# A hybrid encoder layer on eight cores: SP issues the first weight chunks without waiting for an x tile

## The chip, the cores and the metric

The kernel runs on the 8 cores of one Trainium2 chip. Each core computes its own 256 of the 2048 rows of the output; no core talks to another. The metric is the device time of the slowest core in microseconds (us). Engines are named as in the profile: PE is TensorE, DVE is VectorE, ACT is ScalarE, POOL is GpSimd, SP is the engine that here only issues transfers.

## The reference

One layer, in float32, on x of 2048 x 1024:

```python
h = rms_norm(x, norm1_w);  z = h @ w_in          # q, k, v, r, low-rank gate; sliding-window q, k, v
o_gla = gla_mixer(...)                           # gated linear attention, 4 heads, a state carried over 64-row chunks
o_swa = swa_sink_mixer(...)                      # 8 query heads, 2 key heads, window 128, rotary on a quarter, sinks
x = x + concat([o_gla, o_swa]) @ w_out
x = x + conv_ffn(rms_norm(x, norm2_w), w_up, conv_w, conv_b, w_down)   # width-3 causal conv, SiLU gate
return rms_norm(x, final_norm_w)
```

## The kernel before

Each core computes its own rows, with a few rows of halo, and rebuilds the attention state that it needs from the rows before its own. For that it walks over NT = 14 tiles of 128 earlier rows (the prefix). Each tile comes twice, as columns (`x_cols`, for K's projection) and as rows (`x_rows`). Beside this walk it computes the projections of its own rows, `x_own`, in two halves own0 and own1. Every product is made from a high and a low part, so an operand is split once: ACT writes the high part, DVE the low part, and TensorE makes three matmuls of them.

**The stream.** All weights but K's come as 96 chunks of 128 x 1024 float32 (512 KB) through a few slots. `CHUNKS` is their order: sk, sv, sq0 to sq3, and so on. SP issues them one after the other (L442). The first four go to four free slots; each later one waits until the matmuls of the chunk that had its slot are done (`released`, L433). Chunk n is split by `split_weights`, L911 on ACT and L1206 on DVE. In the order tables it is called `w_n`.

**SP's queue at the start.** K's weights in four parts (`wkl`, L425), then the wait at L428 for the first row tile of x (`xr_load0`), then the stream.

**POOL's queue at the start.** It issues the other loads in the order of `ORDER["loads"]`: params, cols0, consts, own0, pos, rows0, own1, w2, window, masks, cols1, w_low, rows1. None of these waits for another load.

| load | KB | load | KB |
|---|---|---|---|
| params | 100.5 | own1 | 768 |
| cols0 | 512 | w2 | 50 |
| consts | 260.5 | window | 288 |
| own0 | 768 | masks | 512 |
| pos | 192 | cols1 | 512 |
| rows0 | 512 | w_low, rows1 | 200, 512 |

 In the profile, SP's transfers are on queue q1 and POOL's on q0; both run on the same 16 DMA engines.

**The order on the engines.** Each engine works through a list written by hand in `ORDER`, and does not overtake. The beginnings matter here:

```python
"pe":  Ka_0 Kb_0 rstd sk sv lowT_0 sq0 ...
"act": wkl0 wkl1 cols_0 wkl2 wkl3 h0 square0 square1 w2 w_0 h1 w_1 rows_0 w_2 rstd Kb_0 sk w_3 ...
"dve": wkln0 wkl0 ... wkl3 cols_0 h_lo0 rope w_0 h_lo1 w_1 rstd tables w_2 Kb_0 newton sv w_3 ...
```

`Ka_0` and `Kb_0` are K's projection of the first prefix tile (L538 to L540 on `a_ps`). `rstd` (L602) multiplies the squares of the own rows with ones: its first four matmuls need square0 (own0), the other four square1 (own1). `h0`, `h1` (L994) and `h_lo0`, `h_lo1` (L1311) are the scaled own rows in high and low parts. `rope` is the angle work on positions (L1295 to L1306). `sk`'s 24 matmuls (L538 to L540 on `own_ps`) need chunk 0 in both parts, and from the 13th on also h_lo1 (L616).

Of the kernel before, what the change touches and what calls it, by code (L numbers as in the profile page):

```python
# [164 lines left out]
def program(nc, t_in, out):  # L165
    sems = {}

    def sem(name):
        if name not in sems:
            sems[name] = nc.alloc_semaphore(name=name)  # L170
        return sems[name]
# [133 lines left out]
    def slot(n):  # L305

        return n % SLOTS if n < LATE else ring[(n - LATE) % len(ring)]

    def nth(n):

        return sum(slot(m) == slot(n) for m in range(n))
# [6 lines left out]
    onum, _ = sb("o_square", [P, GH, MIX], F32, at + 6 * D * 4)  # L318

    _, h2_hi, h2_lo = split_pair("h2", [P, KD, MIX], at)  # L320
    at += 2 * KD * MIX * 4
    x1sq, _ = sb("x1_square", [P, KD, MIX], F32, at)
# [58 lines left out]
    def all_freed(engine):  # L381

        return sem("freed_" + engine), sum(frees(x) == engine for x in steps)

    def released(n):

        name = CHUNKS[n]
        kind = name.rstrip("0123456789")
        if n < V_AGAIN:
            return filled(name)  # L390
        if n < LATE:
            return sem("S"), (n - V_AGAIN) // 2 + 1
        return sem({"out": "out_mm", "gate": "gate_mm", "up": "up_mm", "down": "down_mm"}[kind]), int(name[len(kind):]) + 1
# [22 lines left out]
    def all_of(*items):  # L416

        found = [freed_by(x) for x in items]
        return found[0][0], max(v for _, v in found)

    with nc.Block() as block:
        @block.sync
        def _(sp):
            for q in range(KD // 2):
                sp.dma_start(wkl_raw[:, 2 * q:2 * q + 2], t_in["wkl"].rearrange("p (k n) -> p k n", k=KD)  # L425
                             [:, 2 * q:2 * q + 2]).then_inc(sem(f"wkl_load{q}"), 16)

            sp.wait_ge(sem("xr_load0"), 16)  # L428
            for n in range(len(CHUNKS)):
                s = slot(n)  # L430
                if nth(n):

                    sp.wait_ge(*released(max(m for m in range(n) if slot(m) == s)))  # L433
                elif s == SLOTS:

                    sp.wait_ge(*all_freed("act"))
                    sp.wait_ge(*all_freed("dve"))
                elif s == SLOTS + early:

                    sp.wait_ge(sem("gla_o"), GH)  # L440
                    sp.wait_ge(sem("mix_lo"), 1)
                sp.dma_start(w_raws[s][:], t_in["stream"][n]).then_inc(sem(f"w_load{s}"), 16)  # L442
            sp.wait_ge(sem("fin1"), 1)
            sp.dma_start(out[P:2 * P, 384:], fin[1][:, 384:]).then_inc(sem("store"), 16)
            sp.wait_ge(sem("fin0"), 2)
            sp.dma_start(out[0:P, :], fin[0][:]).then_inc(sem("store"), 16)
            sp.wait_ge(sem("store"), 48)
# [1342 lines left out]
```

## Time and profile before

| | us |
|---|---|
| median of 3 runs | 466.77 |
| lowest, highest | 465.16, 467.38 |
| profiled execution, its time | 468.2 |
| its span on core 7, the slowest | 466.4 |
| spans of the cores | 457.6 to 466.4 |

| engine | busy us | share of the span |
|---|---|---|
| PE | 430.0 | 92% |
| PE weight load | 398.9 | 86% |
| DVE | 349.9 | 75% |
| ACT | 280.9 | 60% |
| POOL | 68.0 | 15% |

The span is the time from the first to the last instruction of a core. PE is the busiest engine over the whole, but these shares are means over stages. Of TensorE's idle time, 16.5 us are at the very start, before its first matmul, and 3.6 us stand before the first matmul that uses a streamed chunk. The DMA queues moved 71.44 MB in all, at a mean of 153 GB/s.

### The profile page before, as it was taken

To read this page: it belongs to the slowest core of one execution; us is meant where nothing else is said; L and a number is where in the kernel's file an instruction comes from. 1 tells how busy PE (TensorE), PEld (TensorE's weight loads), DVE (VectorE), ACT (ScalarE), POOL (GpSimd) and SP (SyncE) were. 2 spreads that over 40 slices of the span, in tenths; PEclk is the share of its full clock that TensorE was granted. 3 is DMA by queue.
4 is the path that set the end of the run, shared out by engine and by line. 5 is a ranking of instruction groups with operands and counts; after the bars stand their busy time and mean duration, and the time that the engine had idled before them with its cause. 6 is when DMAs were issued, how large, how long until landed. Compare 5 with 4: busy or idle time off the path is not lost.

```text
span 466.4 us, 8213 instructions; the slowest of 8 cores (457.6 to 466.4 us)
## 1 busy us (share of the span) xinstructions
PE 430.0 (92%) x3146; PEld 398.9 (86%) x3146; DVE 349.9 (75%) x622; ACT 280.9 (60%) x500; POOL 68.0 (15%) x108
## 2 busy tenths in 40 slices
PE   0569999999999898898999999999999999999993
PEld 0549999889999896796988999999999999999992
DVE  3659795788685888868674968978778788788764
ACT  2468646658864767568663766655555555556533
POOL 6001232331233325211000400000000000000000
PEclk9989999999999999969999999999999999999998
DMA  8973354445354332310464846566666666656102
GB/s 214 256 262 102 127 175 141 136 130 175 130 194 144 135 92 91 91 46 1 154 226 140 297 135 182 186 179 183 195 177 191 190 181 184 184 182 187 43 0 90
DMA packets 19846, 71.44 MB, mean 153 GB/s; under 512 B 2259, under 2 KB 2403, under 8 KB 19808
## 3 DMA queue, kind: packets, MB, share of 16 engines
q1 hardware_dynamic: 14688, 52.30, 35.9%
q0 software_dynamic: 4976, 18.42, 13.1%
q8 instruction: 25, 0.41, 0.3%
q10 hardware_dynamic: 144, 0.20, 0.1%
q14 instruction: 13, 0.11, 0.1%
HBM read 69.86 MB, written 1.05 MB: 152 GB/s over the span
## 4 chain that ended last, share of the span: by engine, by line
PE 71%; DMA 8%; DVE 7%; ACT 6%; issue 5%; POOL 2%; DVEq 0%; ACTq 0%; POOLq 0%
PE own_ps L538 8%; PE own_ps L540 8%; PE own_ps L539 8%; PE kx_ps L538 7%; PE kx_ps L540 6%; PE kx_ps L539 6%; DMA x_rows_raw<-in_x_rows 5%; PE r_ps L538 4%; PE r_ps L540 4%; PE r_ps L539 4%; PE a_ps L538 4%; PE a_ps L539 3%; PE a_ps L540 3%; DMA w_raw<-in_stream 2%; PE own_ps L685 1%
## 5 line engine op out<-in xcount | busy, mean ns | idle before, releaser
L1206 DVE TENSOR_TENSOR w_split<-w_raw,w_split 128x1024 fp32r<-128x1024 f32 x96 | 117.2, 1223 | 8.7 <-ACT w_split L911 8.5
L911 ACT ACTIVATE w_split<-w_raw 128x1024 fp32r<-128x1024 f32 x96 | 100.2, 1048 | 6.2 <-DMA w_raw<-in_stream 6.2
L538 PE MATMUL own_ps<-h_hi,w_split 128*128 128x258 f32 (+1 forms) x320 | 92.5, 289 | 3.6 <-DVE w_split L1206 3.6
L540 PE MATMUL own_ps<-h_hi,w_split 128*128 128x258 f32 (+1 forms) x320 | 91.9, 287 | 0.0
L539 PE MATMUL own_ps<-h_lo,w_split 128*128 128x258 f32 (+1 forms) x320 | 91.7, 287 | 0.0
L538 PEld LDWEIGHTS own_ps<-h_hi,w_split 128*128 128x128 f32 x320 | 60.9, 190 | 5.3 <-DVE w_split L1206 4.3
L539 PEld LDWEIGHTS own_ps<-h_lo,w_split 128*128 128x128 f32 x320 | 61.0, 191 | 0.5
L540 PEld LDWEIGHTS own_ps<-h_hi,w_split 128*128 128x128 f32 x320 | 60.7, 190 | 0.0
L538 PE MATMUL kx_ps<-kd_hi,x_rows_hi 128*128 128x256 f32 x112 | 35.4, 316 | 2.7 <-DVE kd_lo L1262 2.4
L1151 ACT ACTIVATE conv_gate<-gate_scaled,params 128x256 f32<-128x256 f32 x22 | 13.3, 602 | 37.4 <-DVE gate_scaled L1595 37.4
L538 PE MATMUL kx_ps<-w_split,gated_hi 128*128 128x512 f32 x88 | 34.7, 395 | 0.5 <-DVE gated_lo L1628 0.5
L539 PE MATMUL kx_ps<-w_split,gated_hi 128*128 128x512 f32 x88 | 34.8, 395 | 0.0
L540 PE MATMUL kx_ps<-w_split,gated_lo 128*128 128x512 f32 x88 | 34.8, 395 | 0.0
L538 PE MATMUL a_ps<-wkl_hi,x_cols_hi 128*128 128x272 f32 x56 | 18.0, 321 | 16.5 <-DVE x_cols_lo L1222 16.5
L539 PE MATMUL kx_ps<-kd_lo,x_rows_hi 128*128 128x256 f32 x112 | 33.0, 295 | 0.0
L540 PE MATMUL kx_ps<-kd_hi,x_rows_lo 128*128 128x256 f32 x112 | 33.0, 295 | 0.0
L1155 ACT ACTIVATE conv_up<-up_scaled,params 128x256 f32<-128x256 f32 x22 | 13.3, 603 | 28.8 <-DVE up_scaled L1595 28.7
L532 POOL TENSOR_TENSOR final_rstd<-final_ms,minus_half 128x1 f32<-128x1 f32 x2 | 1.1, 552 | 194.8 <-DVE final_ms L1647 194.8
L538 PEld LDWEIGHTS kx_ps<-kd_hi,x_rows_hi 128*128 128x128 f32 x112 | 22.8, 204 | 5.2 <-DVE kd_lo L1262 3.4
L538 PEld LDWEIGHTS a_ps<-wkl_hi,x_cols_hi 128*128 128x128 f32 x56 | 11.6, 208 | 16.9 <-DVE x_cols_lo L1222 16.5
L538 PE MATMUL a_ps<-h_hi,w_split 128*128 128x258 f32 x88 | 25.3, 288 | 0.0
L539 PE MATMUL a_ps<-h_lo,w_split 128*128 128x258 f32 x88 | 24.9, 284 | 0.0
(390 smaller groups left out, 1197.9 us busy)
## 6 DMA issues: line engine op xcount, KB each, us to landing
w_raw<-in_stream SPq DMA_DIRECT2D x96, 512.0 KB, 4.5
x_cols_raw<-in_x_cols POOLq DMA_DIRECT2D x14, 512.0 KB, 4.7
x_rows_raw<-in_x_rows POOLq DMA_DIRECT2D x14, 512.0 KB, 4.0
x_own<-in_x_own POOLq DMA_DIRECT2D x2, 768.0 KB, 15.9
wkl_raw<-in_wkl SPq DMA_DIRECT2D x4, 272.0 KB, 5.5
masks_in<-in_masks POOLq DMA_DIRECT2D x1, 512.0 KB, 20.0
final_norm<-in_final_norm_w POOLq DMA_DIRECT2D x1, 512.0 KB, 4.9
out_dram<-fin SPq DMA_DIRECT2D x1, 512.0 KB, 3.7
```

Of the source, the lines that this page charges most:

```text
L532: pool.tensor_tensor(frs[:, t:t + 1], fms[:, 2 * t:2 * t + 1], nhalf[:], ALU.pow).then_inc(sem("fin_rstd"), 1)
L538: pe.matmul(dst, lhs[0], rhs[0], start=first, stop=False, skip_group_check=check)
L539: pe.matmul(dst, lhs[0], rhs[1], start=False, stop=False, skip_group_check=check)
L540: return pe.matmul(dst, lhs[1], rhs[0], start=False, stop=last, skip_group_check=check)
L685: last = pe.matmul(second(o, w), kq[r, l, c], second(kq[r, l, c], w), start=True, stop=True)
L911: act.activation(w_parts[slot(n)][0], w_raws[slot(n)][:], ACT.Copy).then_inc(sem("w_hi"), 1)
L1151: act.activation(cg[u][:], zg[u][:, 2:MIX], ACT.Identity, scale=cw[:, 2, c:c + 1], bias=cb[:, c:c + 1]).then_inc(sem("gate_tap"), 1)
L1155: act.activation(cu[u][:], zu[u][:, 2:MIX], ACT.Identity, scale=cw[:, 2, NF + c:NF + c + 1], bias=cb[:, NF + c:NF + c + 1]).then_inc(sem(" ...
L1206: dve.tensor_tensor(lo, w_raws[slot(n)][:], hi.bitcast(F32), ALU.subtract).then_inc(sem("w_lo"), 1)
```

## The change

The wait of SP between K's weights and the stream is deleted. No other line is touched, and on every engine the instructions and DMAs stand in the same order as before; only the line numbers behind L428 are one less. SP may issue the first four chunks as soon as it has issued K's weights. The fifth chunk still waits for the matmuls of chunk 0.

```diff
--- before.py
+++ after.py
@@ -425,7 +425,6 @@
                 sp.dma_start(wkl_raw[:, 2 * q:2 * q + 2], t_in["wkl"].rearrange("p (k n) -> p k n", k=KD)
                              [:, 2 * q:2 * q + 2]).then_inc(sem(f"wkl_load{q}"), 16)
 
-            sp.wait_ge(sem("xr_load0"), 16)
             for n in range(len(CHUNKS)):
                 s = slot(n)
                 if nth(n):
```

The slots of the first four chunks are written by nothing else at that time, so the wait guarded no data.

## Rows read from the trace of the kernel before

**Rows 1.** Cores view: span and mean granted TensorE clock of a core.
```profile
core 4: 459.7 us, clock 0.992
...
core 7: 466.4 us, clock 0.977
```

**Rows 2.** Chain of waits of core 7, first 32 us: start us, us, what.
```profile
4.11 16.61 DMA x_rows_raw<-in_x_rows
...
20.73 8.18 DMA w_raw<-in_stream
```

**Rows 3.** Timeline, core 7, ScalarE: start us, us, instruction, [idle before <- releaser].
```profile
12.09 1.06 ACT L921 ACTIVATE x_cols_hi<-x_cols_raw 128x1024 fp32r<-128x1024 f32 x1 [1.80 <-DMA x_cols_raw<-in_x_cols]
...
16.32 2.13 ACT L994 ACTIVATE h_hi<-x_own,params 128x384 fp32r<-128x384 f32 x4 [1.75 <-DMA x_own<-in_x_own]
...
23.27 1.49 ACT L985 ACTIVATE x_own_square<-x_own 128x1536 f32<-128x1536 f32 x1 [3.45 <-DMA x_own<-in_x_own]
...
28.93 1.06 ACT L911 ACTIVATE w_split<-w_raw 128x1024 fp32r<-128x1024 f32 x1 [3.86 <-DMA w_raw<-in_stream]
```

**Rows 4.** Timelines: TensorE and VectorE of core 7, TensorE of cores 1 and 4.
```profile
22.12 5.54 PE L602 MATMUL own_ps<-x_own_square,consts 128*128 128x384 f32 x16
31.30 0.44 PE L538 MATMUL own_ps<-h_hi,w_split 128*128 128x384 f32 x1 [3.64 <-DVE w_split L1206]
...
34.45 0.54 PE L538 MATMUL own_ps<-h_hi,w_split 128*128 128x384 f32 x1
...
25.80 0.36 DVE L1306 TENSOR_SCALAR cos<-cos 128x384 f32<-128x384 f32 x1
...
32.05 2.21 DVE L1311 SCALAR_TENSOR_TENSOR h_lo<-x_own,params,h_hi 128x384 fp32r<-128x384 f32 x4 [0.80 <-ACT h_hi L994]
...
31.00 0.69 PE L538 MATMUL own_ps<-h_hi,w_split 128*128 128x384 f32 x1 [4.34 <-DVE w_split L1206]
...
28.08 0.44 PE L538 MATMUL own_ps<-h_hi,w_split 128*128 128x384 f32 x1 [1.01 <-DVE w_split L1206]
```

**Rows 5.** DMA view, core 7, 0 to 40 us in slices of 1 us.
```profile
DMA  0289969999999997999899999999998431000059
GB/s 0 37 244 367 189 107 234 285 290 293 274 252 164 122 170 243 287 296 247 266 324 351 339 347 347 346 328 328 360 378 335 172 143 57 0 0 0 0 135 365
```

**Rows 6.** DMA view, 0 to 40 us: issues, KB each, median us to landing.
```profile
x_own<-in_x_own POOLq DMA_DIRECT2D x2, 768.0 KB, 15.9
wkl_raw<-in_wkl SPq DMA_DIRECT2D x4, 272.0 KB, 5.5
```

**Rows 7.** DMA view, core 7, totals of 0 to 23.2 and of 0 to 29 us.
```profile
DMA packets 1662, 5.43 MB, mean 234 GB/s; under 512 B 228, under 2 KB 244, under 8 KB 1662
...
DMA packets 2218, 7.44 MB, mean 256 GB/s; under 512 B 294, under 2 KB 310, under 8 KB 2218
```

**Rows 8.** DMA view by queue (packets, MB, share): 5 to 7, 13 to 15, 29 to 31 us.
```profile
q1 hardware_dynamic: 89, 0.18, 39.2%
q0 software_dynamic: 47, 0.16, 39.1%
...
q0 software_dynamic: 77, 0.29, 93.9%
...
q1 hardware_dynamic: 169, 0.62, 77.8%
q0 software_dynamic: 28, 0.09, 14.1%
```

**Rows 9.** Windows view, cores 7, 1, 4; the third number from the end is the granted clock.
```profile
32.00:34.00 2.00, 2.00 (x9) 2.00 (x8) 1.96 (x4) 2.00 (x4) 0.00 (x0) 0.58 0.25 100
34.00:36.00 2.00, 2.00 (x9) 1.84 (x8) 1.86 (x4) 1.97 (x2) 1.74 (x2) 0.56 0.00 0
...
30.00:36.00 6.00, 5.00 (x16) 5.00 (x17) 5.06 (x10) 5.97 (x10) 2.04 (x3) 0.50 0.32 131
...
32.00:34.00 2.00, 2.00 (x14) 2.00 (x13) 1.75 (x11) 1.97 (x4) 1.37 (x3) 1.00 0.01 2
```

## The prediction, made before the changed kernel ran

> **What bounds the kernel now.** I began with the cores view. Core 7 sets the time with a span of 466.4 us, core 4's is 459.7 [rows 1]. Then the chain of waits of core 7, from its start. From 4.11 us it waits 16.61 us for the first row tile of x, then 8.18 us for the first weight chunk, up to 28.91 [rows 2]. A ScalarE and a VectorE split later the first matmul of the projection sk starts at 31.30 us [rows 4]. So the chain goes exactly through the wait that is deleted, on which SP stood until 20.73 us. Read alone, this says "delete it and win up to 16 us". The timelines of ScalarE and the DMA views say why I don't believe it.
>
> ScalarE takes its instructions in the written order. Before the split of chunk 0 (`w_0`, L911) stand square1 (L985), which needs the second half of the core's own x (call its landing L1), and w2 (L1112). On core 7 square1 began at 23.27 us, right behind the landing (L1 = 23.2), and ScalarE had done both at 28.93 - 3.86 = 25.07 us; only those 3.86 us were idle for the chunk [rows 3]. That idle time, and TensorE's 3.64 us that follow from it [rows 4], are all that an earlier chunk can give, and only if L1 stays at 23.2.
>
> It won't stay, since the DMA engines have no free time there. Their busy share by slice of 1 us is 0.9 or more in nearly every slice from 5 to 30 us, and they are done at 34 us [rows 5]. In that stretch they carry what POOL has queued (on queue q0), and the chunks (queue q1) only from 24 us on.
>
> **Part by part.** The edit takes away one wait on SP. No instruction is added and no queue has another order. What it moves are four DMAs of 512 KB, chunks 0 to 3, which SP can issue from about 2.5 us instead of 20.73 us. The fifth chunk waits, as before, for the matmuls of sk.
>
> Step 1, the chunk. It lands earlier than ScalarE can use it. Even at the 8.18 us from issue to landing that it took in the crowded stretch [rows 2], chunk 0 lands far ahead of 25 us. Its wait is over.
>
> Step 2, the loads that it is moved in front of. POOL's queue up to own1 holds params 100.5, cols0 512, consts 260.5, own0 768, pos 192, rows0 512 and own1 768 KB: 3113 KB = 3.19 MB; K's weights on SP's queue are 4 x 272 KB = 1.11 MB [rows 6]. Together 4.30 MB must be in for L1. By 23.2 us the engines had moved 5.43 MB [rows 7]: the landing waits for the slowest of 16 engines, while the faster ones are 1.13 MB ahead with later loads. While both queues had work, they shared: from 5 to 7 us q1 moved 0.18 MB and q0 0.16 MB [rows 8]. At such a share the 1.11 + 2.10 MB of q1, with a start of some 0.6 MB, are through before q0's 3.19 MB are, so all four chunks (4 x 0.524 = 2.10 MB) go ahead of own1. L1 then comes when 5.43 + 2.10 = 7.53 MB are moved. The engines had moved 7.44 MB at 29 us [rows 7] and went on at 378 GB/s [rows 5]: L1 = 29.2 us, if the curve of bytes stays as it is. One weak place in it could be filled: from 13 to 15 us q0 alone moved 0.29 MB [rows 8], where 0.69 MB are moved in 2 us later (345 GB/s). That leaves 0.4 MB of room; the engines called themselves busy all the same, so I count half of it, 0.2 MB or 0.6 us. I take **L1 = 28.6 us**, 5.4 us later than before. Bounds: nothing is delayed, 23.2 us; or 2.10 MB at the slowest long rate of the rows, own0 to own1 in the old run: pos, rows0 and own1, 1472 KB = 1.51 MB in 23.2 - 16.3 = 6.9 us [rows 3], 218 GB/s, so 9.6 us more, 32.8 us.
>
> Step 3, what own0 delays. Two chunks lie ahead of own0 at even shares, 1.05 MB or 3 us: it lands near 19.4 instead of 16.3 us. Covered: TensorE is at Ka_0 and Kb_0 until 22.1 us, and VectorE's angles (L1295 to L1306) end at 25.8 + 0.4 + 3.1 = 29.3 us [rows 4], before it is wanted for chunk 0's second split at about 31.5. Own0 could come 2 us later still before that cover is gone. K's first tile had its data at 12.09 us [rows 3], when q1 still carried K's weights, which stand ahead of the chunks in both kernels; I count it as unmoved.
>
> Step 4, from L1 to the projection. The old run gives the distances [rows 3, 4]. ScalarE could start chunk 0's split 25.07 - 23.2 = 1.87 us after L1. From that start to the end of VectorE's h_lo of the second half it took 34.26 - 28.93 = 5.33 us, so this is at L1 + 7.2 = 35.8 us; the second half of sk's matmuls waits for it (it began at 34.45, right behind it). The other path is TensorE's own: the second half of the rstd matmuls ended 27.66 - 23.2 = 4.45 us after L1, and 12 matmuls of sk at 0.175 us are 2.1 us: L1 + 6.55 at full clock. But the granted clock: after the 3.64 us of idle time core 7 got a mean of 0.58 from 32 to 34 us and of 0.56 from 34 to 36 (for most of it the lower level, 1.2 GHz), and core 1, idle for 4.34 us, 0.50 for all of 30 to 36 us, while core 4, idle for 1.01 us, kept 1.00 [rows 4, 9]. The new kernel has such a gap too, now inside rstd, before own1's half: on core 7 from about 26 to 30 us. What the clock took from core 7 was 2 x 0.42 + 2 x 0.44 = 1.7 us of work: L1 + 8.25 = 36.85 us. The second half of sk so begins at 35.8 to 36.85.
>
> Before, it began at 34.45, and lost 1.55 x 0.44 = 0.65 us of its own to the clock: an effective 35.1 us. TensorE loses 35.8 - 35.1 = 0.7 to 36.85 - 35.1 = 1.75 us, and ScalarE's split of chunk 0 moves from 28.93 to 30.47, by 1.5 us. Both engines are busy nearly without a break behind that. I take **+1.4 us**.
>
> Step 5, does it reach the end? No wait later in the program is on a fixed time, and the cores are an experiment in it: sk began at 28.08 us on core 4 and 31.30 on core 7, 3.2 us apart, plus 1.7 us of clock, and their spans are 6.7 us apart [rows 1, 4]. A shift at the start is a shift at the end, roughly one to one. Core 4 moves too, but has over 6 us to spare.
>
> The sum, on the profiled execution: 468.2 us (span 466.4 and 1.8 around it) + 1.4 = 469.6. That execution lies 1.4 us above the median of 466.77, so for the median I forecast 466.77 + 1.4 = **468.2 us**, 0.3% slower. A measurement of this kernel can tell about 0.5%, 2.3 us, from no change; this counts as no change.
>
> **Rivals.**
> *The stream fills room (faster).* The rate rises when both queues have work, own1 hardly moves, and only TensorE's wait goes. For: between 11 and 17 us core 7 moved as little as 122 GB/s [rows 5], so bytes can be lacking somewhere else than in the engines. Against: busy share 0.9 and more in the same slices. With L1 = 24.7, the second half of sk is at L1 + 7.2 = 31.9, which is 3.2 us better, and TensorE's gap is short enough to keep its clock: about 463.5 us. At the end of this, with L1 = 23.2, 30.4 against 35.1: 4.7 us, 462.1 us.
>
> *The clock (slower).* TensorE's one gap becomes a longer one before own1's half of rstd, and the clock falls right when it resumes, as on core 1, for the 6 us that it stayed down there [rows 9]. TensorE resumes at L1 + 1.6 and has 2.85 us of rstd and 2.1 of sk to do; 6 us at half speed do 3 us of these 4.95, so sk's second half begins at L1 + 1.6 + 6 + 1.95 = L1 + 9.55 = 38.15 us: +3.05 us, 469.8 us; with L1 at 30 us, 471.2. I take 470.3 us for it. It decides from 35.1 + 2.3 = 37.4 us for that start: L1 of 27.9 with the long fall, or of 30.2 without any.
>
> *SP's queue is served first (slower).* When q1's four chunks and q0 ran side by side from 29 to 31 us, q1 moved 0.62 MB and q0 0.09 [rows 8]. If that were a preference, K's first tile (0.62 MB into q0) would land when 1.11 + 2.10 + 0.62 MB and a lead of 0.8 are moved, 4.6 MB, near 21 us instead of 12.09. Ka_0, Kb_0 and rstd ended at 27.66, 15.6 us behind it, with hardly a gap; so now at 36.6 us at the latest, and 12 matmuls of sk at 38.7: up to +3.6 us. Some of the 4.4 us between the tile and Ka_0 went on K's weights, which would now be ready; I take +2.5, 469.3 us. Against it: by 29 us most of the 16 DMA engines may have had nothing left on q0, so the row need not be a preference. The Trainium skill (DMA: Bandwidth & Descriptors, Queues, rings and completion order) says that each engine takes the queues that have work in turn, packet by packet, which speaks against this rival. By that rule the trace agrees only roughly from 5 to 7 us, 89 packets of q1 to 47 of q0, and not from 29 to 31 us, 169 to 28 [rows 8].
>
> *It doesn't do what it says.* There is nothing else ahead of the chunks on SP; it gets no chance.
>
> **How the numbers follow.** Forecast, L1 between about 26.5 and 29.8: 0.53. Stream fills room: 0.14, of which 0.12 is more than 0.5% faster. The clock or a later L1: 0.25. SP's queue first: 0.08, most of it over 0.5%. So faster 0.12, same 0.54, slower 0.34. The range: the upper bound L1 = 32.8 gives +5 us, 471.8; the lower 462.1. I cut the lower one to 464.2, which leaves out most of the faster rival, and keep the upper: **464.2 to 471.8 us**. The forecast's own range is 466 to 469.
>
> **What the new profile would show.** Right: SP has no wait for x's tile, and issues four chunks by 5 us; ScalarE's idle time on core 7 stands in front of own1's square (until about 28.6 us), and none in front of the first split; TensorE waits for x_own_square in the middle of rstd, 3 us or more, and little or nothing for a first split; the DMA rates from 13 to 22 us are not much higher than before; the engines are done at about 33 us. Wrong: own1's square beginning before 26 us (then faster), or after 30 us; K's first tile beginning later than 15 us (the third rival); sk's first matmuls before 31 us; or a later stage that takes the shift up.

## The result, and the profile after

The changed kernel is slower. Over 8 runs of each in turn on one chip its median was 470.48 us, against 466.14 us before; the ratio of the two is 1.0064, with a 95% interval of 1.0038 to 1.0090, so 3.0 us (1.8 to 4.2). The medians alone lie 4.3 us apart; sizes are taken from the ratio throughout. The forecast was 1.4 us slower, called no measurable change, with a limit of 0.5% or 2.3 us for what can be told from no change. The direction and the mechanism are as predicted, the forecast size is about half of what was measured. 470.48 us lies within the stated range (464.2 to 471.8), but outside the forecast's own (466 to 469), and next to the 470.3 us of the rival on the clock. A second comparison on another occasion (below, the last experiment) gave 1.0062. (Runs in which a whole die ran at a lower clock stand in the medians, but not in the ratios.)

The two profiled executions do not show this difference by their times: 467.75 us after and 468.2 us before, spans 465.9 and 466.4. The time is that of the slowest of 8 cores, and one execution is one draw. So the start is compared here by its pieces, and the sizes come from the ratios.

The cores view of the changed kernel (span, granted clock):

```profile
core 4: 465.9 us, clock 0.982
core 5: 461.5 us, clock 0.988
core 7: 459.7 us, clock 0.991
```

Core 4, one of the short ones in [rows 1], is now the slowest, and core 7 is 6 us shorter than it. It is not the odd core that is late, but one of two neighbours; which one changes from run to run and from kernel to kernel.

The chain of waits of core 4, its first 36 us (start us, us, what); compare [rows 2]:

```profile
4.64 24.15 DMA x_own<-in_x_own
...
28.81 1.49 ACT x_own_square L984
...
30.35 5.49 PE own_ps L601 x8
```

The two pieces of [rows 2], x's row tile and then the chunk, are gone. In their place is one piece of 24.15 us, own1 (the second half of the core's own x), and behind it 5.49 us of rstd's matmuls. Timelines of SP and ScalarE on core 4 (start us, us, instruction, [idle before <- what ended it]); compare [rows 3]:

```profile
2.59 3.67 SPq L441 DMA_DIRECT2D w_raw<-in_stream  x4
...
11.83 1.06 ACT L920 ACTIVATE x_cols_hi<-x_cols_raw 128x1024 fp32r<-128x1024 f32 x1 [0.85 <-DMA x_cols_raw<-in_x_cols]
...
17.99 2.13 ACT L993 ACTIVATE h_hi<-x_own,params 128x384 fp32r<-128x384 f32 x4 [3.49 <-DMA x_own<-in_x_own]
...
28.81 1.48 ACT L984 ACTIVATE x_own_square<-x_own 128x1536 f32<-128x1536 f32 x1 [7.32 <-DMA x_own<-in_x_own]
...
30.51 1.04 ACT L910 ACTIVATE w_split<-w_raw 128x1024 fp32r<-128x1024 f32 x1
```

SP issues its four chunks from 2.59 us on. K's first tile is ready at 11.83 us (12.09 before), own0 at 17.99 (16.32 before, predicted 19.4), and own1 at 28.8 us, where [rows 3] has 23.27. The split of chunk 0 has no idle time in front of it any more: it starts right behind square1 and w2, at 30.51 us against 28.93.

TensorE of core 4, VectorE's `h_lo` of the second half, and the granted clock from 30 to 36 us (third number from the end); compare [rows 4, 9]:

```profile
22.05 2.92 PE L601 MATMUL own_ps<-x_own_square,consts 128*128 128x384 f32 x8
30.35 5.49 PE L601 MATMUL own_ps<-x_own_square,consts 128*128 128x384 f32 x8 [5.38 <-ACT x_own_square L984]
35.06 1.09 PE L537 MATMUL own_ps<-h_hi,w_split 128*128 128x384 f32 x1
...
37.91 0.33 PE L537 MATMUL own_ps<-h_hi,w_split 128*128 128x384 f32 x1
...
33.60 2.21 DVE L1310 SCALAR_TENSOR_TENSOR h_lo<-x_own,params,h_hi 128x384 fp32r<-128x384 f32 x4 [0.80 <-ACT h_hi L993]
...
30.00:36.00 6.00, 5.65 (x10) 3.23 (x11) 3.62 (x6) 5.97 (x11) 0.26 (x1) 0.50 0.29 117
```

The gap of 3.64 us ahead of sk is gone, and a gap of 5.38 us stands inside rstd. Behind it rstd's second half takes 5.49 us, where the first half took 2.92 for the same matmuls: the granted clock is 0.50, the lower level of 1.2 GHz, for all of 30 to 36 us. TensorE's row at 37.91 us is sk's 13th matmul, the one that before began at 34.45 us [rows 4]. It did not wait for h_lo, which was done at 35.81 us: the matmuls ahead of it stand one behind the other.

The DMA view of core 4: by queue from 13 to 15 and from 15 to 19 us, the total up to own1's landing, and the slices of 1 us; compare [rows 5, 7, 8]:

```profile
q0 software_dynamic: 68, 0.34, 66.5%
q1 hardware_dynamic: 67, 0.25, 43.1%
...
q0 software_dynamic: 89, 0.32, 61.9%
q1 hardware_dynamic: 89, 0.31, 31.5%
...
DMA packets 2195, 7.37 MB, mean 256 GB/s; under 512 B 285, under 2 KB 301, under 8 KB 2195
...
DMA  0289878999999999799999999999998520000000
GB/s 0 52 263 267 128 179 267 302 292 255 286 284 301 316 278 159 122 165 183 323 335 317 387 340 351 300 300 313 380 377 349 243 89 20 0 0 0 0 0 0
```

Both queues move packets in the stretch of 13 to 15 us, 68 to 67, and from 15 to 19 us, 89 to 89. The total at the landing of own1 is 7.37 MB, for 7.53 predicted. The busy shares are about as high as before (0.7 to 0.9 by slice there) and the weak slices (now 159, 122, 165, 183 GB/s, from 15 to 19 us) are still there, with both queues at work: the new queue's work did not fill them.

### The profile page after: what moved, and what is told of

The parts are those of the page before. It is cut to its first block, busy times and chain, and to the rows that moved or that the text cites. A ratio compares the mean times of both kernels' runs of the same rounds, so it can differ in the third digit from the quotient of the medians.

```text
span 465.9 us, 8213 instructions; the slowest of 8 cores (459.6 to 465.9 us)
## 1 busy us (share of the span) xinstructions
PE 428.1 (92%) x3146; PEld 396.3 (85%) x3146; DVE 350.3 (75%) x622; ACT 281.7 (60%) x500; POOL 67.7 (15%) x108
## 4 chain that ended last, share of the span: by engine, by line
PE 69%; DMA 8%; DVE 8%; ACT 7%; issue 4%; POOL 2%; DVEq 0%; ACTq 0%; POOLq 0%
PE own_ps L537 7%; PE own_ps L539 7%; PE own_ps L538 7%; PE kx_ps L537 7%; PE kx_ps L539 6%; PE kx_ps L538 6%; DMA x_own<-in_x_own 5%; PE a_ps L537 4%; PE a_ps L539 4%; PE a_ps L538 4%; PE r_ps L537 3%; PE r_ps L539 3%; PE r_ps L538 3%; DMA x_cols_raw<-in_x_cols 2%; PE own_ps L601 1%
## 5 line engine op out<-in xcount | busy, mean ns | idle before, releaser
L1154 ACT ACTIVATE conv_up<-up_scaled,params 128x256 f32<-128x256 f32 x22 | 13.2, 602 | 28.8 <-DVE up_scaled L1594 28.8
L537 PE MATMUL a_ps<-h_hi,w_split 128*128 128x258 f32 x88 | 25.3, 288 | 0.0
L538 PE MATMUL a_ps<-h_lo,w_split 128*128 128x258 f32 x88 | 24.9, 283 | 0.0
## 6 DMA issues: line engine op xcount, KB each, us to landing
masks_in<-in_masks POOLq DMA_DIRECT2D x1, 512.0 KB, 24.6
```

The lines of the kernel that those rows point to most:

```text
L537: pe.matmul(dst, lhs[0], rhs[0], start=first, stop=False, skip_group_check=check)
L538: pe.matmul(dst, lhs[0], rhs[1], start=False, stop=False, skip_group_check=check)
L1154: act.activation(cu[u][:], zu[u][:, 2:MIX], ACT.Identity, scale=cw[:, 2, NF + c:NF + c + 1], bias=cb[:, NF + c:NF + c + 1]).then_inc(sem(" ...
```

## The experiments

Theory A, from the prediction: bytes that go ahead of own1 (and of w2 behind it) delay ScalarE's list and rstd, and the gap that this opens costs TensorE its clock. Rivals: any early start of the stream hurts, or helps, whatever its size; the clock does not matter, since ScalarE's list sets the pace; own1 is not what is waited for. All ratios are to the kernel before, run in turn with them on the same chip.

### How many chunks go ahead

One chunk early, the others behind the old wait:

```diff
-            sp.wait_ge(sem("xr_load0"), 16)
             for n in range(len(CHUNKS)):
+                if n == 1:
+                    sp.wait_ge(sem("xr_load0"), 16)
                 s = slot(n)
```

> Chunk 0 alone goes ahead of the x tile's landing, chunks 1 to 3 still wait for it. Theory A (bytes in front of own1 decide): one chunk, 0.52 MB, in place of four delays own1 on a late core from 23.2 to about 24.7 us instead of 28.8; ScalarE's first split then starts at about 26.6 instead of 28.9 us, the gap of TensorE is under 3 us and it keeps its clock: 2.3 us plus some clock better than the kernel before, about 463 us against 466.1, and 7 us under the changed kernel. Rival B (any early start of the stream hurts, for instance because the two queues get in each other's way): like the changed kernel, 469 to 470 us. Rival C (the gain is given back later): 466 us.

Ratio 0.9942 (0.9915 to 0.9969): 2.7 us faster than before. ScalarE and TensorE of core 3, a late one (own1 here landed last on cores 1, 3, 5 and 7, at 23.4 to 24.4 us):

```profile
24.46 1.48 ACT L986 ACTIVATE x_own_square<-x_own 128x1536 f32<-128x1536 f32 x1 [3.50 <-DMA x_own<-in_x_own]
...
26.16 1.04 ACT L912 ACTIVATE w_split<-w_raw 128x1024 fp32r<-128x1024 f32 x1
...
30.93 1.06 ACT L912 ACTIVATE w_split<-w_raw 128x1024 fp32r<-128x1024 f32 x1 [1.71 <-DMA w_raw<-in_stream]
...
26.00 2.85 PE L603 MATMUL own_ps<-x_own_square,consts 128*128 128x384 f32 x8 [0.69 <-ACT x_own_square L986]
```

The split of chunk 0 stands at 26.16 us with no idle time in front of it, 2.8 us ahead of [rows 3]; rstd's second half takes 2.85 us, at full clock, behind a gap of 0.69. Only chunk 1 is waited for now, 1.71 us. So an early start does not hurt in itself, and rival B of this run falls.

Two chunks early (the same with `n == 2`):

> Chunks 0 and 1 go ahead, 2 and 3 still wait for the x tile. Bytes ahead of own1 decide: with none early a late core had own1 at 23.2 us, with one 23.4 to 24.4, with four 27.9 to 29.1; so with two 25.5 to 26.5. ScalarE's first split then starts at 27.3 to 28.3 us, against 28.4 to 29.0 in the kernel before, and chunk 1, for which the kernel with one early waited 1.3 to 1.7 us, is there. TensorE's gap is 2.5 to 3.5 us and keeps or loses its clock by chance. 0 to 1.5 us better than before, ratio 0.997 to 1.000, between one chunk (0.9942) and four (1.0064). If the early start itself helped or hurt and not the bytes, two would be like one, or like four.

Ratio 0.9978 (0.9948 to 1.0008), between one and four as expected, though by the intervals it is clearly apart from four only. ScalarE of core 3:

```profile
26.02 1.49 ACT L986 ACTIVATE x_own_square<-x_own 128x1536 f32<-128x1536 f32 x1 [3.87 <-DMA x_own<-in_x_own]
...
27.71 1.04 ACT L912 ACTIVATE w_split<-w_raw 128x1024 fp32r<-128x1024 f32 x1
```

The other direction, with all four chunks later:

```diff
-            sp.wait_ge(sem("xr_load0"), 16)
+            sp.wait_ge(sem("xo_load1"), 16)
```

> The kernel before with SP's wait on own1's landing in place of rows0's: the chunks start 2.5 us later on a late core (23.2 in place of 20.7). Own1 stays at 22 to 23.2 us. If the kernel before is bound by chunk 0 there (3.9 us of ScalarE's idle time), chunk 0 lands 1 to 2.5 us later and the kernel is slower by that and by a longer gap: ratio 1.003 to 1.007. If chunk 0 were not what it waits for, no difference.

Ratio 1.0068 (1.0047 to 1.0089): slower, as much as the changed kernel. ScalarE of core 5:

```profile
22.88 1.49 ACT L985 ACTIVATE x_own_square<-x_own 128x1536 f32<-128x1536 f32 x1 [3.11 <-DMA x_own<-in_x_own]
...
30.40 1.06 ACT L911 ACTIVATE w_split<-w_raw 128x1024 fp32r<-128x1024 f32 x1 [5.73 <-DMA w_raw<-in_stream]
```

Own1 is early here, and the idle time is in front of chunk 0, 5.73 us of it. TensorE has its gap ahead of sk (2.1 to 6.2 us over the cores), and the granted clock fell behind it on seven of the eight cores, so the ratio holds that too. So there are two ways to be late at the same instruction, and the kernel before stood between them. In one table, over the four late cores of each profiled execution:

| chunks ahead of x's tile | own1's square starts | first split starts | ratio |
|---|---|---|---|
| 0, wait on own1 | 21.8 to 22.9 | 29.6 to 30.7 | 1.0068 |
| 0 (before) | 22.3 to 23.3 | 28.4 to 29.0 | 1 |
| 1 | 23.5 to 24.5 | 25.2 to 26.2 | 0.9942 |
| 2 | 25.7 to 26.0 | 27.4 to 27.7 | 0.9978 |
| 4 (the change) | 27.9 to 29.1 | 29.6 to 30.8 | 1.0064 |

Each chunk puts own1 off by 1.1 to 2.2 us on a late core (0.52 MB are 1.5 us at 345 GB/s), and in this table the ratio follows the first split, by which the gap and the clock go as well.

### What stands ahead of own1 and w2

The changed kernel, with own1 ahead of pos and rows0 in POOL's order:

```diff
-        params cols0 consts own0 pos rows0 own1 w2 window ...
+        params cols0 consts own0 own1 pos rows0 w2 window ...
```

> The changed kernel, with POOL's own1 load ahead of pos and rows0. Theory A (the landing of own1 decides): 704 KB = 0.72 MB fewer stand in front of it, at even shares with the last of the stream about 0.7 to 1.4 MB fewer in all, so it lands 2 to 4 us earlier, at 25 to 26.5 us on a late core; TensorE's gap shrinks to 2 or 3 us and mostly keeps its clock: 465 to 466.5 us. Rival B (the loss has another cause than own1): 470 us. rows0 is needed only at 33 us, positions from about 22 us on, so they should not take its place.

Ratio 1.0048 (1.0022 to 1.0075), slower than expected, though own1 was earlier than expected. ScalarE and VectorE of core 1:

```profile
21.95 1.48 ACT L984 ACTIVATE x_own_square<-x_own 128x1536 f32<-128x1536 f32 x1 [0.40 <-DMA x_own<-in_x_own]
29.73 0.42 ACT L1111 ACTIVATE w_aug<-w_raw 128x256 fp32r<-128x256 f32 x1 [6.29 <-DMA w_raw<-in_w]
...
25.43 0.36 DVE L1294 CAST rotated<-positions 128x384 f32<-128x384 int32 x1 [3.02 <-DMA positions<-in_pos]
```

Own1 is there before 22 us, and on the latest core at 23.2. But ScalarE's list has w2 (its instruction writes `w_aug`) between square1 and the first split, and w2 had stayed where own1 used to be: 6.29 us idle for a load of 50 KB. VectorE also waited 3 us for the positions, which had come to stand behind own1. The expectation had looked at own1 alone. The next kernel moves rows0 only, behind both:

```diff
-        params cols0 consts own0 pos rows0 own1 w2 window ...
+        params cols0 consts own0 pos own1 w2 rows0 window ...
```

> The changed kernel, with POOL's rows0 behind own1 and w2. The run with own1 ahead of pos and rows0 had own1 before 23 us on late cores, but w2, which ScalarE's list has between square1 and the first split, landed as late as own1 had before (26.9 to 29.7 us). Here nothing but rows0 changes place. If bytes ahead of own1 and w2 decide: 0.52 MB fewer, both 1.4 to 1.8 us earlier, first split at about 28.8 on a late core where the changed kernel has 29.6 to 30.8: 1.5 to 2 us better than the changed kernel, near 469 us with this chip's 467.3 for before. If own1's place decides nothing: 470.5.

Ratio 0.9975 (0.9948 to 1.0003). That is 0.89% or 4.1 us under the changed kernel, from 512 KB in another place, where 1.5 to 2 were expected. Core 5, a late one:

```profile
26.74 1.49 ACT L984 ACTIVATE x_own_square<-x_own 128x1536 f32<-128x1536 f32 x1 [4.78 <-DMA x_own<-in_x_own]
...
28.44 1.04 ACT L910 ACTIVATE w_split<-w_raw 128x1024 fp32r<-128x1024 f32 x1
...
28.28 4.54 PE L601 MATMUL own_ps<-x_own_square,consts 128*128 128x384 f32 x8 [3.35 <-ACT x_own_square L984]
```

Own1 came 2.2 us earlier on late cores (26.0 to 26.7 us, for 27.9 to 29.1), and some 2 us on the early ones (22.4 to 23.2, for 24.9 to 25.1), and the gap is 3.35 us instead of 5.4. The clock still fell, for a shorter time: rstd's second half took 4.54 us here and on cores 0 and 2, 2.85 on core 7. So more came back than the 2.2 us; the rest I put down to the clock, which this run does not separate.

The loads in the order in which they are needed, without any unused work:

```diff
-            sp.wait_ge(sem("xr_load0"), 16)
             for n in range(len(CHUNKS)):
+                if n in (1, 2):
+                    sp.wait_ge(sem(f"xo_load{n - 1}"), 16)
                 s = slot(n)
...
-        params cols0 consts own0 pos rows0 own1 w2 window ...
+        params cols0 consts own0 pos own1 w2 rows0 window ...
```

> Chunk 0 early, chunk 1 when own0 has landed, chunks 2 and 3 when own1 has landed, and rows0 behind w2: the loads in the order in which they are needed. With chunk 0 alone early, ScalarE waited 1.3 to 1.7 us for chunk 1 after the second half of h. Here chunk 1 takes rows0's place in the stretch ahead of own1, so own1 stays at 21 to 24.5 us, and that wait goes: 0 to 1.5 us better than with chunk 0 alone, 463 to 464.5 us where before has 467.3. If rows0, now last, becomes the late one (ScalarE wants it from about 29 us on): no gain over chunk 0 alone.

Ratio 0.9939 (0.9917 to 0.9961). ScalarE of core 7:

```profile
22.22 1.48 ACT L986 ACTIVATE x_own_square<-x_own 128x1536 f32<-128x1536 f32 x1 [1.54 <-DMA x_own<-in_x_own]
...
23.91 1.04 ACT L912 ACTIVATE w_split<-w_raw 128x1024 fp32r<-128x1024 f32 x1
...
30.62 1.06 ACT L912 ACTIVATE w_split<-w_raw 128x1024 fp32r<-128x1024 f32 x1 [0.56 <-DMA w_raw<-in_stream]
```

It beats both kernels, by 0.6 and by 1.2%, but is not told apart from one chunk early (0.9942). Chunk 1 is there in time; the wait of 0.56 us at 30.62 us is for chunk 2. On its later cores the first split starts at 23.9 to 24.6 us, some 1.4 us earlier than with one chunk, and that does not reach the end. TensorE ends rstd early and then waits for VectorE's split of chunk 0, 1.2 us on core 3 and 1.6 on core 7: VectorE is the one that is late now: on core 3 that split comes right behind its angle work, at 27.56 us.

### The clock by itself

Unused matmuls that keep TensorE at work in its gap, in the changed kernel:

```diff
                 last = pe.matmul(... ones, own_sq[:, k, :] ...)
+                if k == KD // 2 - 1:
+                    for _ in range(12):
+                        pe.matmul(own[:, BANK["sk"], 0:KEYS], ones, own_sq[:, 0, :], start=True, stop=True)
```

> The changed kernel with 12 more matmuls of 128x384 (about 0.3 us each, 3.6 us in all) in the middle of rstd, into a bank that sk overwrites; they fill part of TensorE's gap ahead of own1's half. Their product is used by nothing. If the clock is half of the loss (theory A, step of the clock): late cores (own1 at 28 to 29 us) resume at full clock, rstd's second half takes 2.9 instead of 5.5 us, about 2.2 to 2.6 us better, 467.5 to 468 us; early cores lose up to 2 us but have 4 to spare. If the clock does not matter for the end (rival B): 470 to 471 us, as the changed kernel or slower by up to 1 us.

Ratio 1.0068 (1.0040 to 1.0096). No gain, but not for rival B's reason. TensorE of core 3:

```profile
25.53 7.90 PE L604 MATMUL own_ps<-x_own_square,consts 128*128 128x384 f32 x24
33.27 2.74 PE L601 MATMUL own_ps<-x_own_square,consts 128*128 128x384 f32 x8
35.56 0.63 PE L537 MATMUL own_ps<-h_hi,w_split 128*128 128x384 f32 x1
```

The 12 matmuls took 7.90 us, 0.65 each (a float32 matmul of this shape is two rows of the profile, and I had read one row as one matmul). They overran the gap. The clock was held (1.00 on all eight cores), rstd's second half took 2.74 us, but sk started at 35.56 us, 0.5 us later than on core 4 of the changed kernel. And they overran it by far more on the early cores: on core 0 rstd's second half began at 33.49 us, where the changed kernel has it at 26.68. All eight cores were now as late as the late four.

With 6 of them, which fit:

> The changed kernel with 6 unused matmuls of 128x384 in the middle of rstd. The run with 12 showed that one takes 0.65 us, not 0.3, so that those 12 (7.9 us) held the clock but pushed sk to 35.1 to 35.8 us, where the low clock had put it: same start, same time. Six are 3.9 us and end inside a late core's gap (5.4 to 6.2 us). If the low clock behind the gap is a part of the loss: a late core starts sk near 33.2 in place of 35.1 to 35.8 us, the second half of sk is then set by h_lo at about 35.8 instead of 37.9: up to 2 us better than the changed kernel, 468.5 to 469 us. If ScalarE's order alone sets what follows: 470 to 471 us.

Ratio 1.0028 (1.0004 to 1.0053): 0.36% or 1.7 us better than the changed kernel. TensorE of core 6, the latest of this run (own1's square at 29.44 us, later than any in the changed kernel's first profile), and its clock from 30 to 36 us:

```profile
25.54 4.03 PE L604 MATMUL own_ps<-x_own_square,consts 128*128 128x384 f32 x12
30.97 2.85 PE L601 MATMUL own_ps<-x_own_square,consts 128*128 128x384 f32 x8 [1.40 <-ACT x_own_square L987]
33.48 0.51 PE L537 MATMUL own_ps<-h_hi,w_split 128*128 128x384 f32 x1
...
36.49 0.44 PE L537 MATMUL own_ps<-h_hi,w_split 128*128 128x384 f32 x1 [0.56 <-DVE h_lo L1313]
...
30.00:36.00 6.00, 4.96 (x20) 3.56 (x20) 3.00 (x5) 6.00 (x10) 0.00 (x0) 1.00 0.41 168
```

At full clock, sk starts at 33.48 instead of 35.06 us, although own1 was 0.6 us later. Its second half, at 36.49 us, now waits for h_lo, 0.56 us, as the prediction's other path had it. Own1 was not touched by this edit (25.6 to 29.4 us over the cores), nor were ScalarE's waits, and the clock stayed at 1.00 on all eight cores, so the 1.7 us are what the low clock cost the changed kernel. Each of the two ratios has an interval of about 1.2 us to either side, so their difference is only just clear of nothing (about 0 to 3.4 us). It is not yet a part of the 3.0 us between the two kernels: for that, one has to know what the clock cost the kernel before.

The same in the kernel before, behind rstd. First 8 of them, sized by the same wrong figure:

```diff
                     last.then_inc(done, 1)
+                    for _ in range(8):
+                        pe.matmul(own[:, BANK["sk"], 0:KEYS], ones, own_sq[:, 0, :], start=True, stop=True)
```

> The kernel before with 8 more matmuls of 128x384 (2.4 us) behind rstd, in TensorE's gap ahead of sk; their product is used by nothing. If the low clock behind that gap costs late cores 1.7 to 3 us (theory A): 464 to 465 us against 466.1. If the clock there is hidden by the wait for h_lo (rival B): 466 us, no difference. If it falls all the same, since 1.3 us of gap stay: 466 us too, and the granted clock of late cores from 31 to 36 us shows which of the two.

Ratio 0.9999 (0.9972 to 1.0026). They take 5.32 us, and the gap is 1.0 to 4.3 us [rows 4, 9]. The granted clock was 1.00 from 28 to 38 us on all eight cores. So the clock was kept and no time won. Sk began at 30.4 to 32.6 us over the cores, where the kernel before has 28.0 to 31.4; I take it that the overrun took what the clock gave. Then 4:

> The kernel before with 4 unused matmuls (2.6 us) behind rstd in place of the 8 (5.3 us) that overran the gap of 3.6 to 4.3 us. If the low clock behind the gap costs a late core 0.6 to 3 us: 465 to 466 us where the kernel before has 467.3 by the last job. If that is hidden behind h_lo: no difference.

Ratio 0.9968 (0.9946 to 0.9990): 1.5 us (0.5 to 2.5) faster than before. TensorE of core 7, and its clock from 34 to 36 us:

```profile
27.11 2.74 PE L605 MATMUL own_ps<-x_own_square,consts 128*128 128x384 f32 x8
31.97 0.44 PE L538 MATMUL own_ps<-h_hi,w_split 128*128 128x384 f32 x1 [2.12 <-DVE w_split L1208]
...
34.00:36.00 2.00, 2.00 (x7) 1.64 (x6) 2.00 (x4) 1.97 (x4) 1.14 (x1) 0.50 0.00 0
```

On this core, whose chunk 0 was the latest, the unused matmuls leave 2.12 us of the gap, and the clock falls all the same (0.81 from 32 to 34, 0.50 from 34 to 36, 0.84 from 36 to 38 us). On the other seven at most 1.7 us are left, and it stays at 1.00 up to 44 us; without the unused matmuls it fell on four cores (1, 3, 5 and 7). So the kernel before lost its clock behind that gap too, and most of it back is worth 1.5 us.

That sets the run with 6 matmuls in its place. With unused matmuls in both kernels the ratios are 1.0028 and 0.9968: the changed kernel is still slower by 0.6%, 2.8 us (about 1.3 to 4.3). The low clock cost both kernels about the same, 1.7 and 1.5 us, and what is left between them with the clock mostly held is nearly the whole difference. So the late own1, with what waits for it, is shown as a cost by itself; that the clock makes the difference between the two kernels larger is not shown: these runs put it at 0.2 us, far inside the intervals.

### The changed kernel again

> The changed kernel again, beside the two others on the same chip. 1.0064 as in the first comparison, within 0.26%. Two more looks at its cores: each pair of neighbouring cores has one with own1 at 25 us and one at 28 to 29, and which of the two it is changes from run to run.

Ratio 1.0062 (1.0033 to 1.0092). Core 3, the slowest (468.7 us):

```profile
30.18 1.49 ACT L984 ACTIVATE x_own_square<-x_own 128x1536 f32<-128x1536 f32 x1 [6.24 <-DMA x_own<-in_x_own]
...
31.72 5.49 PE L601 MATMUL own_ps<-x_own_square,consts 128*128 128x384 f32 x8 [3.12 <-ACT x_own_square L984]
```

Within each pair of neighbours (0 and 1, 2 and 3, and so on) one had own1's square at 25.3 to 26.3 us and the other at 28.1 to 30.2. The late ones are cores 1, 3, 5 and 6 here; they were 1, 3, 4 and 6 in the first profile and the odd ones in [rows 1]. Here the clock fell even at rstd's first half on core 3 (4.51 us, behind 1.78 us of idle time), and on early cores behind the smaller gaps of 2.1 to 2.6 us (4.2 to 4.5 us for the second half).

## Why the prediction was right, and where its size was off

The point of the forecast was that the wait's 16 us on the chain are worth nothing, since ScalarE's list and the DMA engines' time lie behind it. It held. The size did not: 3.0 us is above the 2.3 us up to which the forecast counted as no change (chance 0.54), so what came is what it called slower (0.34). That the time still lies in the stated range is owed to its upper end, which stood for a late own1 and not for the clock; by step 4's own numbers the same L1 of 32.8 us with the long fall of the clock gives 42.35 - 35.1 = 7.25 us, beyond that range.

- **Step 1, chunk 0 is in time.** Right: no idle time ahead of the first split.
- **Step 2, own1's landing.** Right, and close: 28.6 us forecast, 28.8 on core 4, for 7.37 MB moved against 7.53. Part of that is luck: half of the weak slices' room was counted as filled, 0.6 us, and it was not; 0.16 MB fewer than counted had to move, about 0.5 us at 345 GB/s, and the two errors cancelled. What the step had wrong is where this is: it took the odd cores for the late ones. The late one of a pair changes.
- **Step 3, own0 and K's tile.** Right in kind. Own0 came at 18.0 us, not 19.4, and no work waited longer for the first tile. The cover held.
- **Step 4, the path through TensorE.** This is the term that was mis-sized. VectorE's path came out as forecast: h_lo of the second half ended at 35.81 us, for 35.8. For TensorE's own path it took 1.7 us for the clock, read off core 7 of the kernel before, and put sk's second half at 36.85 us at the latest. It began at 37.91. The gap of 5.4 us cost core 4 the upper level for all of 30 to 36 us, 3 us of work, as on core 1 in [rows 9]; that row stood among the prediction's own and was used for the rival on the clock (38.15 us, +3.05 us). The rival's price, L1 + 9.55, is 0.4 us above what came. It had a chance of 0.25. The gap that step 4 worked out, 26 to 30 us, lies between core 7's 3.64 us and core 1's 4.34, and 5.38 were measured; as the slowest of eight cores is the time, core 1's row was the safer one to go by. Not every late core paid it: sk's second half began at 38.45 us on core 6, but at 35.99 and 35.59 on cores 1 and 3. The kernel before was read on one core as well: cores 7 and 5 lost least of its four late ones, while cores 1 and 3 had a clock of 0.50 from 30 to 36 us. And the step read the start at 34.45 us as a wait for h_lo (done at 34.26); in that trace the twelfth matmul starts at 34.13 us and they stand 0.32 us apart, so it was TensorE's own pace at the low clock. What the experiments leave open is how the 1.6 us that the forecast lacked are shared: with the clock mostly held in both kernels 2.8 us stay, with an interval that still holds the forecast's 1.4.
- **Step 5, does it reach the end.** It does. Measured were 3.0 us, where TensorE's second half of sk moved by 37.91 - 35.1 = 2.8 between these two cores. Over the four late cores of a profiled execution, sk's last matmul starts at 37.3 us on average before, and at 38.9 and 40.0 in the two executions of the changed kernel. Over all 104 cores of the 13 profiled executions, the span grows by 0.94 us for each us by which that matmul starts later, with a scatter of 1.6 us. Much of that scatter comes later on, and it is why two executions can't show the difference. From the 12th to the 14th time that ScalarE writes `low_aug` (L939 before, L938 after) it takes 28.4 us on core 7 before and 25.3 us on core 4 after, and core 7 had lost its clock again there:

```profile
196.00:200.00 4.00, 4.00 (x28) 3.72 (x27) 2.31 (x8) 4.00 (x20) 0.10 (x1) 0.52 0.02 4
200.00:204.00 4.00, 4.00 (x26) 3.66 (x26) 3.44 (x6) 2.67 (x5) 0.00 (x0) 0.50 0.00 0
```

  The step also looked at one core; the time is the slowest of eight, with four late ones, each with its own falls of the clock.
- **The rivals.** That SP's queue is served first is out: K's tile is unmoved, and the queues moved 68 packets to 67 from 13 to 15 us and 89 to 89 from 15 to 19. The Trainium skill (DMA: Bandwidth & Descriptors, Queues, rings and completion order) has each engine take the queues that have work in turn; by that rule the trace agrees in these two stretches. From 5 to 7 us it was 118 of q1 to 64 of q0, and no row shows whether every engine had work on both. That the stream fills room is out by the slices of 15 to 19 us. The fall of the clock came as the rival had it on cores 4 and 6; that it is what separates the two kernels is not shown.
- Not listed at all was that a part of the change would help: chunk 0 alone early is 0.58% faster than before. The sum treated the four chunks as one thing.

## What to carry to other kernels

When a wait that holds back loads is deleted, list the loads in the order in which the engines' queues need them, small ones too, and count the bytes that now go ahead of each; the chain of waits names the wait, but ScalarE's own list named what came next. Release as much as is needed first and no more: here one chunk gained 2.7 us and four lost 3.0. And price a new gap of TensorE by the matmuls behind it at the lower clock, taken from the worst core in the profile, since the slowest of eight cores is what is measured. Price the gap that goes away in the same manner: only the difference counts, and here the old gap had cost about as much.

## What was not expected of the hardware

- Two neighbouring cores with the same program and the same loads share unequally at the start: in most pairs of most profiled executions one had own1 some 2 to 4 us later than the other, and which one is not fixed. In the changed kernel core 4 falls to 159, 122, 165 and 183 GB/s from 15 to 19 us, at busy shares of 0.7 to 0.9, while its neighbour, core 5, moves 389, 411, 385 and 399 in the same slices of its own time. Why it is one of a pair was not tried, and stays open.
- The same gap did not always cost the clock. Over the 104 cores of the 13 profiled executions, in their first 44 us, it fell on all 22 whose longest gap was 3.35 us or more, on 15 of the 25 with 1.96 to 3.13 us, and on none of the 57 with less (one of the 15 fell first behind 1.78 us, ahead of its longest gap). Later in the program it fell behind less: on core 7 of the kernel before a gap of 1.2 us ends at 195.8 us, ahead of the two rows shown above.
- The clock of one gap was worth 1.7 us (0 to 3.4) of the whole time in the changed kernel and 1.5 us (0.5 to 2.5) in the kernel before, bought back with six and four matmuls whose product nobody reads.
